# The opening's squares ahead of splits and lambda, and an output gate broadcast by row quarters: a two-layer gated-branch trunk on one core

## The diff under test

In the opening, `lead_in` gets a sixth entry, so the splits of slots 5, 6 and 7 stand behind the last `VN` step. `LSG` moves ahead of the last but one `TK`, with `gvb` first. `LAM` moves behind the first `F sgg`. In the output gate, `DG` becomes one VectorE operation that writes the products of 32 columns of an identity (`eye`, loaded in place of `sel`) with both gate vectors, and `GR` four products of 32 rows and 512 columns, into PSUM banks 4 to 7; ScalarE copies them out in two strided copies, and `FA` also waits for these. `GR` no longer takes one of the two turning PSUM buffers. The folds move to other places. The new order is `M0 DG M1 P0 GR P1 FD0 M2 M3 P2 P3 FD1 M4 M5 P4 P5 FD2 M6 M7 P6 P7 FD3 FA`.

```diff
-        s += [("F", "sgg", f)] + some(1) + [("F", "sgu", f)] + some(1) + [("SG", f)] + some(f < 3)
+        s += [("F", "sgg", f)] + [("LAM",)] * (l + f == 0) + some(1) + [("F", "sgu", f)] + some(1) + [("SG", f)] + some(f < 3)
...
-    for c in range(2):
-        last.insert(1 + 8 * c, ("DG", c))
-        last.insert(6 + 8 * c, ("GR", c))
     for g in range(GROUPS):
-        last.insert(4 + 4 * g, ("FD", g))
+        last.insert(4 + 5 * g, ("FD", g))
+    last.insert(1, ("DG",))
+    last.insert(4, ("GR",))
     last.append(("FA",))
...
-        add(0, ("HK", k), ("HL", k), ("TK", k - 1))
+        add(0, ("HK", k), ("HL", k), *[("LSG",)] * (k == KT - 1), ("TK", k - 1))
...
-    add(0, ("LSG",), ("LAM",), ("TK", KT - 1))
+    add(0, ("TK", KT - 1))
...
-USES_D = {"F", "VT", "SG", "M", "P", "YT", "FB", "GR"}
+USES_D = {"F", "VT", "SG", "M", "P", "YT", "FB"}
...
-        lead_in = [("HK", 0), ("HK", 2), ("HK", 4), ("HK", 6), ("HL", 7)]
+        lead_in = [("HK", 0), ("HK", 2), ("HK", 4), ("HK", 6), ("HL", 7), ("VN", TILES - 1)]
...
-            act_e.dma_start(sel[:], A["sel"]).then_inc(sems["first"], 16)
+            act_e.dma_start(eye[:], A["eye"]).then_inc(sems["first"], 16)
...
+                        load(gvb[:], A["sg_norm_g"][layer].partition_broadcast(P))
                         load(wsT[:], A["sg_wT"][layer])
                         load(bsb[:], A["sg_b"][layer])
-                        load(gvb[:], A["sg_norm_g"][layer].partition_broadcast(P))
...
-                        act_e.wait_ge(sems["dready"], count.step("dready"))
-                        act_e.activation(grow[:, step[1], :], dflat(PLAN.buf[i], 1024), ACT.Copy).then_inc(sems[f"free{b}"], 1)
-                        act_e.wait_ge(sems[f"free{b}"], count.own(f"free{b}"))
+                        act_e.wait_ge(sems["gready"], count.step("gready"))
+                        for c in range(2):
+                            act_e.activation(grow[:, c, :].rearrange("p (k r j) -> p r k j", r=4, j=32),
+                                             ps[:, 4:8, :].rearrange("p r (k c j) -> p r k c j", c=2, j=32)[:, :, :, c, :],
+                                             ACT.Copy).then_inc(sems["gcopied"], 1)
+                            act_e.wait_ge(sems["gcopied"], count.own("gcopied"))
...
-                        c = step[1]
-                        if c:
-                            dve.wait_ge(sems["dready"], count.step("dready", ("GR", 0)))
-                        for k in range(KT):
-                            dve.tensor_scalar(diag[:, k, :], ident[:], ggate[:, k, c:c + 1], None, ALU.mult).then_inc(sems["diag"], 1)
-                            dve.wait_ge(sems["diag"], count.own("diag"))
+                        dve.tensor_tensor(diag, eye[:].unsqueeze(1).unsqueeze(1).to_broadcast([P, KT, 2, 32]),
+                                          ggate[:].unsqueeze(3).to_broadcast([P, KT, 2, 32]), ALU.mult).then_inc(sems["diag"], 1)
+                        dve.wait_ge(sems["diag"], count.own("diag"))
...
                         pe.wait_ge(sems["fold"], count.step("fold", ("FD", GROUPS - 1)))
+                        pe.wait_ge(sems["gcopied"], count.before("gcopied"))
...
-                        pe.wait_ge(sems["diag"], count.step("diag", ("DG", step[1])))
-                        for k in range(KT):
-                            ins = pe.matmul(dflat(b, 1024)[:, k * P:(k + 1) * P], ones[:], diag[:, k, :], start=True,
-                                            stop=True)
-                        ins.then_inc(sems["dready"], 1)
+                        pe.wait_ge(sems["diag"], count.step("diag", ("DG",)))
+                        for name in ("expd", "atready", "pvfree", "kout"):
+                            pe.wait_ge(sems[name], count.before(name))
+                        for r in range(4):
+                            rows_of = slice(32 * r, 32 * r + 32)
+                            ins = pe.matmul(ps[:, 4 + r, :], ones[rows_of, :], diag[rows_of].rearrange("p k c j -> p (k c j)"),
+                                            start=True, stop=True)
+                        ins.then_inc(sems["gready"], 1)
```

More of the change, by code:

```diff
@@ L131 @@
     ("LFN",): {"load": 16},
-    ("DG",): {"diag": 8},
-    ("GR",): {"dready": 1, "free": 1},
+    ("DG",): {"diag": 1},
+    ("GR",): {"gready": 1, "gcopied": 2},
     ("FD",): {"chain": 5, "fold": 1},
@@ L494 @@
         "acthi", "actlo", "copied", "fold", "vcopied", "rope", "qtready", "qtfree", "tanhd", "htp", "hfree", "hhi", "hlo", "dmod",
-        "load", "bload0", "bload1", "bload2", "bload3", "store", "bias", "kout", "diag", "yout", "chain", "mixd",
+        "load", "bload0", "bload1", "bload2", "bload3", "store", "bias", "kout", "diag", "gready", "gcopied", "yout", "chain", "mixd",
         "first", "crow", "pro", "early", "xload0", "xload1", "xload2", "xload3", "xload4", "setup", "tanhc", "silu", "rows",
@@ L563, in program @@
         ones = sb("ones", [P, P])
+        eye = sb("eye", [P, 32])
         subln = sb("subln", [P, DEPTH])
@@ L587, in program @@
         lam = sb("lam", [P, DEPTH, 8])
-        R1 = overlay(8704, [("X", [P, TILES, D_MODEL]), ("silw", [P, KT, 32]), ("roww", [P, 2, 512]), ("sel", [P, 2])],
+        R1 = overlay(8704, [("X", [P, TILES, D_MODEL]), ("silw", [P, KT, 32]), ("roww", [P, 2, 512])],
                      [("vn", [P, TILES, 512]), ("wsT", [P, 8, P]), ("bsb", [P, 4, P]), ("gvb", [P, 512]),
@@ L599, in program @@
                      [("gpad2", [P, 4, NTOK]), ("nko", [P, 512])],
-                     [("EO", [P, GROUPS, 2, NTOK]), ("fgate", [P, 2, NTOK]), ("diag", [P, KT, P])],
+                     [("EO", [P, GROUPS, 2, NTOK]), ("fgate", [P, 2, NTOK]), ("fold", [P, KT, P])],
                      [("xres", [P, TILES, D_MODEL]), ("junk", [P, D_MODEL]), ("hz", [P, D_MODEL])])
@@ L606, in program @@
         plain, ropeC, ropeS, nko, EO, fgate = (R2[n] for n in ("plain", "ropeC", "ropeS", "nko", "EO", "fgate"))
-        grow, xres, diag, junk = R1["grow"], R2["xres"], R2["diag"], R2["junk"]
+        grow, xres, diag, junk = R1["grow"], R2["xres"], R2["fold"][:, 0:4, :].rearrange("p a (b c j) -> p (a b) c j", b=2, c=2), R2["junk"]
         spare = gate_m[:].rearrange("p a t -> p (a t)")[:, 0:SLOT]
@@ L612, in program @@
         rows_t = flat[:, 0:2 * SLOT].rearrange("p (c k) -> p c k", c=2)
-        silw, roww, sel = (R1[n] for n in ("silw", "roww", "sel"))
+        silw, roww = (R1[n] for n in ("silw", "roww"))
         quarter_bank = (4, 7, 7, 7)
@@ L632, in program @@
         XST, VST, YST = 1, 2, 3
-        both = diag[:].rearrange("p k c -> p (k c)")
+        both = R2["fold"][:].rearrange("p k c -> p (k c)")
         less, more = both[:, 0:FOLDED], both[:, 512:512 + FOLDED]
@@ L1581, in _ @@
                         for m in range(4):
-                            ins = pe.matmul(ps[:, quarter_bank[q], 2 * m:2 * m + 2], roww[:, q % 2, m * P:(m + 1) * P], sel[:],
+                            ins = pe.matmul(ps[:, quarter_bank[q], 2 * m:2 * m + 2], roww[:, q % 2, m * P:(m + 1) * P], eye[:, 0:2],
                                             start=True, stop=True)
@@ L1889, in constants @@
         "colmask": np.where(inside.reshape(P, 8, 8, 8)[:, :, 0], 0.0, NEG).reshape(P, 64).astype(np.float32),
-        "sel": np.tile(np.eye(32, 2, dtype=np.float32), (4, 1)),
+        "eye": np.tile(np.eye(32, dtype=np.float32), (4, 1)),
         "rope_c": tiles(cos), "rope_s": tiles(sin),
```

## What the kernel has to compute

```
shift, scale, gate = split(silu(cond) @ w_mod + b_mod, 3)
h = rms_norm(x, g_pre) * (1 + scale) + shift
y_sg = u * (W_s norm(v) + b)                      # spatial gating, chunks of 128 positions
y_diff, y_na = differential attention, neighbourhood attention
y_f = real(fft2(h over positions and channels))   # Fourier mixing, 4 channel groups
mixed = sum over branches of sigmoid(merge_b) * ((y_b * silu(gate_b)) @ p_b)
out = rms_norm(mixed @ w_o, g_post)
x = x + gate * out
```

## The kernel as it stood

| | |
|---|---|
| median of 3 runs | 1982.43 us (1982.02 to 1983.99) |
| profiled execution | 1982.22 us |
| its span, first to last instruction | 1979.9 us |
| mean granted TensorE clock | 0.988 of full speed |
| PE, PEld busy | 96%, 89% |
| DVE, ACT, POOL busy | 47%, 34%, 30% |

### Its profile

One profiled execution on the slowest core, in us unless ns is written; L12 is line 12 of the kernel. 1 busy time (PEld: TensorE's weight loads), 2 busy tenths in 40 slices (PEclk: granted clock), 3 DMA queues, 4 the chain that ended last, 5 costly groups with the idle time before them and its releaser, 6 DMA issues.

```text
span 1979.9 us, 31247 instructions
## 1 busy us (share of the span) xinstructions
PE 1899.4 (96%) x12568; PEld 1764.7 (89%) x12568; DVE 937.9 (47%) x1505; ACT 679.4 (34%) x1295; POOL 591.4 (30%) x279
## 2 busy tenths in 40 slices
PE   7699999999999999999999999999999999999997
PEld 4697888989999999999878988988999999999996
DVE  2498788634355462421352144666254546433123
ACT  5322345524433221322352234453334332222221
POOL 2434322222222332233334332222322223323331
PEclk9899999999999999999999999999999999999999
DMA  7444421122121211122332221111212112212231
GB/s 305 149 162 148 153 96 44 54 83 67 65 65 65 96 64 54 64 75 75 128 117 75 91 75 65 48 50 44 96 65 75 54 65 95 75 35 84 75 122 59
DMA packets 51102, 172.17 MB, mean 87 GB/s; under 512 B 6800, under 2 KB 7440, under 8 KB 50960
## 3 DMA queue, kind: packets, MB, share of 16 engines
q1 hardware_dynamic: 41024, 146.60, 21.6%
q10 hardware_dynamic: 9936, 23.59, 3.4%
HBM read 162.82 MB, written 7.34 MB: 86 GB/s over the span
## 4 chain that ended last, share of the span: by engine, by line
PE 82%; DVE 10%; ACT 3%; issue 3%; DMA 1%; POOL 1%; ACTq 0%; SPq 0%; DVEq 0%; POOLq 0%
PE ps L1653 57%; PE ps L1526 4%; PE ps L1528 4%; PE ps L1527 4%; DVE mixed L1086 2%; PE ps L1760 2%; PE ps L1769 1%; PE ps L1779 1%; PE ps L1719 1%; PE ps L1734 1%; DVE nparts L1302 1%; ACT Pm L997 1%; DVE Pm L1364 1%; PE ps L1722 1%; PE ps L1804 1%
## 5 line engine op out<-in xcount | busy, mean ns | idle before, releaser
L729 POOL TENSOR_TENSOR wlo<-raw,whi 128x1024 fp32r<-128x1024 f32 x224 | 559.6, 2498 | 1238.0 <-ACT whi L786 1235.7
L1653 PE MATMUL ps<-bufA,whi 128*128 128x320 f32 x2816 | 538.4, 313 | 20.6 <-DVE vn L1204 16.3
L1653 PE MATMUL ps<-bufB,whi 128*128 128x320 f32 x2816 | 540.7, 314 | 7.1 <-DVE vn L1204 3.9
L1653 PEld LDWEIGHTS ps<-bufA,whi 128*128 128x128 f32 x2816 | 440.5, 189 | 30.4 <-issue 25.8
L1653 PEld LDWEIGHTS ps<-bufB,whi 128*128 128x128 f32 x2816 | 442.7, 190 | 16.9 <-issue 12.3
L1653 PE MATMUL ps<-bufB,wlo 128*128 128x320 f32 x1408 | 322.5, 310 | 0.0
L1653 PE MATMUL ps<-bufA,wlo 128*128 128x320 f32 x1408 | 322.0, 310 | 0.0
L786 ACT ACTIVATE whi<-raw 128x1024 fp32r<-128x1024 f32 x224 | 237.6, 1061 | 213.3 <-PE ps L1653 123.7
L1653 PEld LDWEIGHTS ps<-bufB,wlo 128*128 128x128 f32 x1408 | 236.9, 189 | 0.0
L1653 PEld LDWEIGHTS ps<-bufA,wlo 128*128 128x128 f32 x1408 | 236.3, 189 | 0.0
L1484 DVE SCALAR_TENSOR_TENSOR z<-gate_m,ps 128x640 f32<-128x640 f32 x48 | 39.4, 822 | 226.3 <-PE ps L1653 225.9
(11 more groups left out here) (226 smaller groups left out, 2035.5 us busy)
## 6 DMA issues: line engine op xcount, KB each, us to landing
raw<-in_wstream SPq DMA_DIRECT2D x224, 512.0 KB, 3.3
stage<-in_wstream SPq DMA_DIRECT2D x32, 512.0 KB, 4.3
stage<-in_w_mod SPq DMA_DIRECT2D x16, 512.0 KB, 12.6
out_y_sample<-X ACTq DMA_DIRECT2D x8, 512.0 KB, 2.6
Pm<-in_rpb ACTq DMA_DIRECT2D x12, 256.0 KB, 3.3
X<-in_x_sample SPq DMA_DIRECT2D x4, 512.0 KB, 5.4
xres<-in_x_sample ACTq DMA_DIRECT2D x4, 512.0 KB, 5.7
xres<-out_y_sample ACTq DMA_DIRECT2D x4, 512.0 KB, 5.3
```

The costliest lines, as they stand in the source:

```text
L729: pool.tensor_tensor(wlo[:, s % SPLITS, :], raw[:, s % RAWS, :], whi[:, s % SPLITS, :].bitcast(F32), ALU.subtract).then_inc(sems["lo"], 1)
L1653: ins = pe.matmul(ps[:, 2 * b + n, 0:HALF], wt[:, cols], src[:, part, base + k, n * HALF:(n + 1) * HALF], start=k == 0 and wt is hi and pa ...
```

## Timing with the edit

Change in run time: +0.27%.

The changed kernel takes 1988.32 us (median of 12 runs) against 1981.84 us for the kernel before (12 runs): a ratio of 1.0027, 95% interval 1.0018 to 1.0035. It is slower by some 5 to 6 us, and the forecast was +6.7. The profiled execution of the changed kernel took 1986.51 us (span 1984.1, mean granted clock 0.987), 1.8 under its median, so the two profiles differ by 4.3 us, less than the medians.

What follows compares the result with a forecast made beforehand. TensorE is busy nearly throughout, so time is won or lost only where its queue stands still or its clock is low. Output gates +14.2 us and opening -7.5 sum to +6.7 on 1982.2: 1989.0 us, range 1979 to 1995.

Steps and rivals of the forecast that it cites:

- Start of the first `sgg` product: Layer 0 opening: earlier loads let TensorE start at 65.0, 13.5 us earlier; the 2.4 us of low clock left open.
- Splits behind the squares: Opening: raw tile 8, split by 74.6, precedes ScalarE's Tanh, so VectorE is through at 76.4 instead of 73.9.
- Lambda: Opening, VectorE between first `sgg` product and first `DM`: dots until 78.2, small operations until 79.7, product over `rows` until 82.0.
- The meeting: Opening: POOL's split 9 and VectorE's two-input operation do not run together, costing 2.4 us, until 84.4.
- Second `sgg` product: Layer 0 opening: begins at 87.9 instead of 96.17, after TensorE idles 5 to 7 us behind VectorE's `sgate`.
- Broadcast: Output gate: four products side by side take 1.0 us instead of two groups of 1.78; -2.5 us per layer.
- The stall behind `z`: Output gate: TensorE's 1.36 us stall behind VectorE, made by the diagonals with two folds, goes; -1.4 us per layer.
- The last fold: Output gate: `FD` 3 right in front of `FA` idles TensorE 8.6 us per layer, 6.4 without POOL's split.
- Low clock: Output gate: after the idle at the last fold the clock falls, costing 2.4 us more per layer.
- Rival A: Splits miss VectorE at the folds and in part of lambda: gate +9.8, opening 10.7, sum -1, 1981; chance 0.25.
- Rival B: All four split meetings (lambda, `DM` 0, two folds) and ScalarE's raw-tile wait gone: -4.1, 1978; chance 0.11.
- rival C: Broadcast quarters run one after the other and loads land late: +14.5, 1997; chance 0.04.

Runs made afterwards that it cites:

- experiment 3: The kernel before with only the change's opening: 1974.53 us, ratio 0.9965; with only its output gate: 1996.29 us, 1.0067.
- Experiment 2: The changed kernel with eight unread products of 512 columns before the wait for the last fold: 1984.11 us, ratio 1.0011 to the kernel before.
- experiment 1: The changed kernel with the four folds put back four steps apart instead of five: 1965.85 us, ratio 0.9917 to the kernel before.
- experiment 6: The changed kernel with the splits at the gate product behind `FA` one step later: 1984.66 us, 1.0015; a first edit moved nothing: 1987.24 us, 1.0027.
- experiment 5: The kernel of experiment 1 with lambda right behind the last normed value tile: 1963.61 us, 0.9899; right behind the three loads: 1963.70 us, 0.9903.

## Looking back

### Why the prediction was right

The sum, +6.7, and the sign were right: +6.5 by the medians, +5.4 by the ratio, and 2 x 6.8 - 7.5 = +6.1 by the milestones of the traces. The terms, one by one:

- **Start of the first `sgg` product.** Forecast 65.0, measured 66.34. `gvb`, now the first of the three loads, landed in 4.3 us, as forecast (4.2); but the last is now `bsb`, and it took 5.5, between the ends given. The low clock behind it, left open there, came, and cost 1.8 us.
- **Splits behind the squares.** Raw tile 8 was split from 73.77 to 74.83, as forecast (73.5 to 74.6), but held nobody: TensorE, 1.3 us later and slowed by the clock, finished its product only at 75.17. This step failed in its consequence; the gate's product ended at 76.9 for 76.4.
- **Lambda.** From the dots to the product over `rows` the forecast goes from 78.2 to 79.7, 1.5 us where its words say 1.3; it took 1.6 (78.29 to 79.91).
- **The meeting.** Forecast at the first dot of `DM` 0, +2.4. It came at the product over `rows`, +2.1 (4.42 for 2.29), and the dots then took 1.22 each. The mechanism and the price were right, the place was not.
- **Second `sgg` product.** Forecast 87.9, measured 87.86. The idle before it was 4.4 us, outside the 5 to 7 given, as the product before it ended later. That the two times agree to 0.04 us is luck in the tenths: split 8, which holds the first dot, ended at 77.40 for 77.1, and the meeting cost 0.3 less than forecast. In the trace the opening has won 7.5 us, as forecast, up to 406 us; by the opening alone (experiment 3) it is 6.9.
- **Broadcast.** Forecast 1.0 us in place of 3.56, measured 1.07. The Trainium skill (TensorE: Matmul & The Clock Gate, Measured speedup vs the span model) has 3.07 times, which made it 1.1 us, an estimate; the trace has 3.4 / 1.07 = 3.2 times, with the 3.4 taken from the pace of single products. Experiment 2 has passes of 128 rows and 512 columns one after the other, sixteen in 7.03 us, so eight would take 3.5.
- **The stall behind `z`.** It went with the sixteen diagonals, not with the folds' new places: experiment 1 has the folds four steps apart and no stall, the opening alone has both the diagonals and the stall. That `GR` no longer takes a turn of the PSUM buffers was changed together with them and is not tested apart.
- **The last fold.** Forecast 8.6 us of idle, measured 8.30 in both layers, 2.02 of them POOL's split (experiment 6; forecast 2.2). Low clock: forecast 2.4, measured 2.1 (experiment 2). Per layer 8.3 + 2.1 - 2.5 - 1.4 = 6.5 by these terms and 6.8 by milestones, for 7.1; the gate alone gave +13.3 for +14.2. One reading is wrong without weight in the sum: before, the last fold stood six products ahead of `FA`, not four.

Rival A needed the splits to miss VectorE at the folds and in part of lambda. Experiment 6 makes the first alone: the fold then costs 6.28 us (A had 6.4), and the time is 1.0015, some 3 us above the kernel before, where A, with its share of lambda, had 1 below. In the kernel as written the splits met VectorE at both folds and in lambda. Rival B needed all four meetings gone and failed at lambda and at both folds; rival C failed at the broadcast, which ran side by side.

### What to carry to other kernels

A step that a later product waits for must stand far enough ahead of it for everything that may lengthen it: here three products of distance made a fold of 6 us free, and none made it cost some 10, first the idle and then the clock. When a program written in order gains in one place and loses in another, build each half alone; the halves here added up to within the interval, and the better half hid behind one number in the order of steps. A split or a load that waits for data must not stand in an in-order queue ahead of work that another engine is waiting for.

### What the runs showed of the hardware that was not expected

After an idle of 4.13 us the first six products ran at full pace (66.34 to 67.30) and the next at half, so the clock fell only after TensorE had begun again; after 4.72 us, in experiment 1, the first ones were already at half pace (1.40 us for the group that takes 0.75 at full clock). The length of the idle does not decide which of the two comes: the same restart of the opening alone came after 4.12 us and was at half pace at once, and that of experiment 2 came after 4.62 us and began at full pace:

```profile
67.04 1.40 PE L1653 MATMUL ps<-bufA,whi 128*128 128x320 f32 x4 [4.12 <-DVE vn L1204]
66.67 0.91 PE L1653 MATMUL ps<-bufA,whi 128*128 128x320 f32 x4 [4.62 <-DVE vn L1207]
```

Nor is the low stretch always shorter behind a shorter idle: 8.30 us of idle left some 4 us of it, 6.28 us some 5.3 (755.93 to 761.23). So the length of an idle of 4 to 5 us does not tell here what the low clock behind it will cost.

In the meetings looked at, the operation that began second waited for nearly the whole rest of the first, whichever engine it was on. The fold's addition (752.89, behind a split that ended at 755.06) was through at 755.74, and in experiment 5 a split of POOL that came behind VectorE's product (76.01 to 80.16) ran from 79.42 to 82.43, 3.01 us instead of 2.41. In both, as in the opening, the end is 0.14 to 0.15 us ahead of the first one's end plus the second's own time.
